# Spreading the pooling input tiles over the state-space steps of a hybrid encoder, with three late angle buffers and VectorE's gate rows at the head of a step

**Trace summary.** One profiled execution on the slowest core, in us unless ns is written; L12 is line 12 of the kernel. 1 busy time (PEld: TensorE's weight loads), 2 busy tenths in 40 slices (PEclk: granted clock), 3 DMA queues, 4 the chain that ended last, 5 costly groups with the idle time before them and its releaser, 6 DMA issues.

```text
span 2473.1 us, 35291 instructions; the slowest of 8 cores (2453.8 to 2473.1 us)
## 1 busy us (share of the span) xinstructions
PE 2304.5 (93%) x11549; PEld 1091.0 (44%) x11549; DVE 1560.7 (63%) x2161; ACT 1173.6 (47%) x1647; POOL 271.8 (11%) x445
## 2 busy tenths in 40 slices
PE   5768779999999999999999888999999999999998
PEld 3324454444444443444444445444444444444544
DVE  6775785788876676765564576778887642333333
ACT  5755645677722422442356655676662330334021
POOL 3140010111112001000000011111102100000000
PEclk8879889999999999999999999999999999999999
DMA  8895584434268357555858666343426744343651
GB/s 253 254 240 113 147 186 107 107 68 110 54 159 186 117 117 163 129 106 107 196 112 203 119 166 152 90 109 78 98 54 188 176 99 77 63 77 60 145 103 69
DMA packets 170962, 318.78 MB, mean 129 GB/s; under 512 B 42840, under 2 KB 90784, under 8 KB 165152
## 3 DMA queue, kind: packets, MB, share of 16 engines
q0 software_dynamic: 58432, 161.77, 33.9%
q1 hardware_dynamic: 110048, 150.56, 20.5%
q10 hardware_dynamic: 2304, 4.20, 0.5%
HBM read 361.18 MB, written 68.26 MB: 174 GB/s over the span
## 4 chain that ended last, share of the span: by engine, by line
PE 75%; DVE 8%; DMA 6%; issue 5%; ACT 5%; SPq 1%; POOL 0%; DVEq 0%; ACTq 0%; POOLq 0%
PE ps L1068 17%; PE ps L1086 16%; PE ps L983 12%; PE ps L999 6%; PE ps L1032 4%; PE ps L967 4%; PE ps L856 2%; PE ps L851 2%; PE ps L842 2%; DVE arena L1987 1%; DMA arena<-x 1%; PE ps L962 1%; PE ps L797 1%; DMA arena<-wout 1%; DMA angscr<-arena 1%
## 5 line engine op out<-in xcount | busy, mean ns | idle before, releaser
L983 PE MATMUL ps<-arena 128*128 128x512 bf16 x2048 | 483.6, 378 | 2.4 <-ACT arena L1432 1.3
L1068 PE MATMUL ps<-arena 128*128 128x512 bf16 x2048 | 449.8, 380 | 8.3 <-DVE arena L2217 8.3
L1086 PE MATMUL ps<-arena 128*128 128x512 bf16 x2048 | 449.5, 378 | 0.0
L1569 ACT ACTIVATE arena<-ps 128x512 f32<-128x512 f32 x256 | 152.8, 599 | 404.7 <-PE ps L1068 387.5
L1068 PEld LDWEIGHTS ps<-arena 128*128 128x128 bf16 x2048 | 199.2, 98 | 251.4 <-issue 14.3
L2217 DVE SCALAR_TENSOR_TENSOR arena<-ps,arena 128x512 bf16<-128x512 f32 x256 | 176.4, 691 | 207.0 <-ACT arena L1569 201.3
L983 PEld LDWEIGHTS ps<-arena 128*128 128x128 bf16 x2048 | 198.0, 97 | 246.2 <-issue 6.7
L1086 PEld LDWEIGHTS ps<-arena 128*128 128x128 bf16 x2048 | 198.5, 97 | 236.3
L1432 ACT ACTIVATE arena<-ps,arena 128x512 f32<-128x512 f32 x256 | 174.4, 689 | 229.7 <-PE ps L983 223.1
L999 PE MATMUL ps<-arena 128*128 128x512 bf16 x1024 | 262.5, 378 | 3.4 <-DVE arena L2028 2.7
L2238 DVE SCALAR_TENSOR_TENSOR arena<-ps,arena 128x512 f32<-128x512 f32 x128 | 96.2, 751 | 244.2 <-PE ps L1086 244.2
(11 more groups left out here) (256 smaller groups left out, 2983.6 us busy)
## 6 DMA issues: line engine op xcount, KB each, us to landing
arena<-adat POOLq DMA_DIRECT2D x80, 512.0 KB, 5.5
arena<-wff POOLq DMA_DIRECT2D x32, 1024.0 KB, 10.7
arena<-wff POOLq DMA_DIRECT2D x64, 512.0 KB, 9.8
arena<-angscr SPq DMA_DIRECT2D x128, 128.0 KB, 5.2
arena<-wgate POOLq DMA_DIRECT2D x64, 256.0 KB, 4.3
arena<-xscr SPq DMA_DIRECT2D x16, 1024.0 KB, 6.1
xscr<-arena SPq DMA_DIRECT2D x6, 2048.0 KB, 13.2
arena<-x SPq DMA_DIRECT2D x16, 512.0 KB, 8.1
```

The costliest lines, as they stand in the source:

```text
L983: mm = pe.matmul(gate_bank(t), lhsT=B.wgb[w % 2][:, kc, :], rhs=B.hT[:, kc, tt * 512:(tt + 1) * 512], start=kc == 0, stop=kc == 7)
L1068: mm = pe.matmul(banks[2 + g % 3], lhsT=B.w1b[fi % 2][:, kc, fc % 4 * 128:(fc % 4 + 1) * 128], rhs=B.h2[:, kc, t2 * 512:(t2 + 1) * 512], s ...
L1086: mm = pe.matmul(banks[5 + o % 2], lhsT=w2[:, fc, :], rhs=B.f1[:, fc, t2 * 512:(t2 + 1) * 512], start=fc == 0, stop=fc == 15)
L1569: act.activation(out=B.fsq[g % 2], in_=banks[2 + g % 3], func=AF.Square).then_inc(f_act.sem, f_act.mark(l, g))
```

**Old kernel.**

- median of three runs: 2473.67 us (2470.56 to 2731.85)
- profiled execution: 2474.79 us, span 2473.1 us (core 3, the slowest)
- granted TensorE clock, both dies: 0.977
- TensorE busy: 2304.5 us, 93%
- VectorE busy: 1560.7 us, 63%
- ScalarE busy: 1173.6 us, 47%
- chain that ended last: TensorE 75%, VectorE 8%, DMA 6%, issue 5%, ScalarE 5%
- layer 0, 200 to 220 us: TensorE busy 18.06 of 20 us, VectorE 6.45
- layer 0, 240 to 260 us: TensorE 15.61, VectorE 1.62
- layer 0, 300 to 320 us: TensorE 11.58 at a granted clock of 0.67, VectorE 18.79
- layer 0, 320 to 340 us: TensorE 12.97 at 0.82, VectorE 18.65
- layer 0, 360 to 380 us: TensorE 20.00, VectorE 4.86

**Computes.**

```
h = rmsnorm(x, norm1_g[l]) * (1.0 + sc1) + sh1
z = h @ w_in[l]
zp, zs, zr, zg, zm = jnp.split(z, SPLITS, axis=-1)
ya = pool_mixer(zp, ...)    # window means minus token, a linear map of each group, a scale
yb = ssm_mixer(zs, ...)     # B: x = B u; h = scan(a, x) in both directions; y = Re(C h) + D u; GLU
yc = rglru_mixer(zr, zg, ...)
yd = gmlp_mixer(zm, ...)    # D: see below
merged = sum_k(sigmoid(h @ w_gate + b_gate)_k * (y_k @ w_branch_k))
x = x + g1 * (merged @ w_out[l])
x = x + g2 * (square(relu(h2 @ w_ff1[l])) @ w_ff2[l])

def gmlp_mixer(z, norm_g, w_s, b_s):
    u, v = jnp.split(jax.nn.gelu(z), 2, axis=-1)
    v = rmsnorm(v, norm_g)
    vc = v.reshape(Bsz, L // 128, 128, GMLP_GROUPS, GMLP_GC)
    sv = jnp.einsum('gqp,bnpgc->bnqgc', w_s, vc) + b_s.T[None, None, :, :, None]
    return u * sv.reshape(Bsz, L, W_GMLP)
```

**Patch.** In layer 0 twelve of the pooling input tiles stood between the first three states, and four in the last steps of the table making, with `wp` before them; the mix loop started at step 3. Now only `gu` is made among the tables; `wp` and `utok` 0 stand in step 0, and the other fifteen `utok` are spread over steps 1 to 11. `gv` moves from steps 1, 2 and 5 to 8 into steps 3 to 5 and 7 to 10, and `sv` 8 to 15 into steps 11 to 13, three at most in a step. The `gv` 0 to 7 that were in steps 1 and 2 by the table ran after all of `utok`. The folded pooling weights of layer 0 go to another place, which is free only after the last tables (`a_k` of quarter 3), and the transfers of layer 0 are queued in another order. VectorE makes part of the next quarter's tables before it reads the kernel coefficients of the present one. In both layers VectorE makes the `vn` of the next step before the unit of this step, where it made them after the unit and the `sv` products. Layer 1's angles, made during the MLP, get a third buffer.

```diff
--- before.py
+++ after.py
@@ -241,7 +241,7 @@
     B.Cst = [A.bf16(16 * 128).rearrange("p (n m) -> p n m", n=16) for _ in range(2)]
     B.kst = [A.bf16(128).rearrange("p (g h) -> p g h", g=8) for _ in range(2)]
     prep_end = A.top
-    B.angs = [B.BTo.rearrange("p n m -> p (n m)")[:, i * 1024:(i + 1) * 1024] for i in range(2)]
+    B.angs = [B.BTo.rearrange("p n m -> p (n m)")[:, i * 1024:(i + 1) * 1024] for i in range(3)]
     A.top = scr
     B.ssc = A.f32(192).rearrange("p (i n) -> p i n", i=3)
     B.par = [A.f32(64) for _ in range(6)]
@@ -269,7 +269,7 @@
     B.wgu = [w_buf(), wgu1]
     B.wpo = [w_buf(), wpo1]
     B.wpot = [B.wpo[l].rearrange("p k n -> p (k n)").rearrange("p (g n) -> p g n", g=4) for l in range(DEPTH)]
-    B.wpf = [first_sq.bitcast(BF16).rearrange("p (k n) -> p k n", k=8), wgu1]
+    B.wpf = [wgu1, wgu1]
     assert A.top <= x_top + 9216
 
 
@@ -537,10 +537,12 @@
         def fill_at(l, k):
 
             if l == 0:
-                gv = {1: (0, 1, 2, 3), 2: (4, 5, 6, 7)}.get(k, range(2 * k - 2, 2 * k) if 5 <= k < 9 else ())
-                sv = range(2 * k - 10, 2 * k - 8) if 5 <= k < 9 else range(2 * k - 12, 2 * k - 10) if 10 <= k < 14 else ()
+                if k == 0:
+                    return [("wp", n) for n in range(8)] + [("utok", 0)]
+                gv = range(3 * k - 9, min(3 * k - 6, 8)) if 3 <= k < 6 else range(2 * k - 6, 2 * k - 4) if 7 <= k < 11 else ()
+                sv = range(2 * k - 12, 2 * k - 10) if 6 <= k < 10 else range(3 * k - 25, min(3 * k - 22, 16)) if 11 <= k < 14 else ()
                 po = range(4 * k - 52, 4 * k - 48) if 13 <= k < 17 else ()
-                ut = ()
+                ut = {1: (1, 2, 3), 2: (4, 5, 6), 5: (7,), 6: (8, 9), 7: (10,), 8: (11,), 9: (12,), 10: (13,), 11: (14, 15)}.get(k, ())
             else:
                 if k < 2:
                     return [("gu", n) for n in (range(4, 12), range(12, 16))[k]]
@@ -553,8 +555,7 @@
             pools = [("po", n) for n in po]
             return [("gv", n) for n in gv] + [("utok", n) for n in ut] + pools + [("sv", n) for n in sv]
 
-        first_at = [[("gu", n)] + ([("wp", n - 8)] if n >= 8 else []) for n in range(16)] + [[("utok", n)] for n in range(16)]
-        first_fills = [f for fills in first_at for f in fills]
+        first_fills = [("gu", n) for n in range(16)]
         fills_of = [([("gu", n) for n in range(4)] if l > 0 else []) + [f for k in range(17) for f in fill_at(l, k)] for l in range(DEPTH)]
         fill_no = [{f: i for i, f in enumerate(fills)} for fills in fills_of]
 
@@ -572,10 +573,16 @@
         def first_out(u):
             return ang_out[u % 2] if u < 6 or 10 <= u < 12 else ang_out[2 + (u - 6) % 6]
 
+        def late_at(u):
+            return u % 4 % 3
+
+        def quarter_out(P, l, q):
+            for u in range(4 * q + 1, 4 * q + 4):
+                P.wait_ge(ang_out[late_at(u)], l, u)
+
         def angles_out(P, l):
             if l > 0:
-                P.wait_ge(ang_out[0], l, 14)
-                P.wait_ge(ang_out[1], l, 15)
+                quarter_out(P, l, 3)
                 return
             for u in range(10, 16):
                 P.wait_ge(first_out(u), 0, u)
@@ -757,14 +764,9 @@
                 pe_zs(P, 0, tt)
             for s in range(8, 32):
                 pe_prep(P, 0, s // 8, s % 8)
-                for fill in first_at[s - 12] if s >= 12 else []:
-                    pe_fill(P, 0, *fill)
+                if 12 <= s < 28:
+                    pe_fill(P, 0, *first_fills[s - 12])
             pe_state(P, 0, 0)
-            for i in range(20, 32):
-                pe_fill(P, 0, *first_at[i][0])
-                if i in (21, 24):
-                    pe_state(P, 0, i // 3 - 6)
-            pe_output(P, 0, 0)
 
         def pe_late_sum(P, tt):
             P.wait_ge(r_sq, 1, 0, tt)
@@ -802,9 +804,9 @@
         def pe_mix(P, l):
 
             for k in range(18):
-                if (0 if l > 0 else 2) < k < 16:
+                if 0 < k < 16:
                     pe_state(P, l, k)
-                if (2 if l > 0 else 4) < k < 17 and k % 2 == 1:
+                if 2 < k < 17 and k % 2 == 1:
                     pe_output(P, l, k // 2 - 1)
                 for kind, n in fill_at(l, k) if k < 17 else []:
                     pe_fill(P, l, kind, n)
@@ -831,8 +833,9 @@
                 before = fills_of[l][no - 2]
                 P.wait_ge(p_dve if before[0] == "sv" else p_act, l, *before)
             elif l == 0:
-                P.wait_ge(p_act, 0, "utok", 15)
+                P.wait_ge(p_act, 0, "gu", 15)
                 P.wait_ge(a_bt, 0, 3, 7)
+                P.wait_ge(a_k, 0, 3)
             else:
                 P.wait_ge(f_dve, 0, "x", 63)
                 P.wait_ge(r_rt, 1, 0, 3)
@@ -1210,14 +1213,9 @@
                             act_angle_out(P, u - 1)
                 if s == 12:
                     P.wait_ge(zs_out, 0, 3)
-                for fill in first_at[s - 12] if s >= 12 else []:
-                    act_fill(P, 0, *fill)
+                if 12 <= s < 28:
+                    act_fill(P, 0, *first_fills[s - 12])
             act_states(P, 0, 0)
-            for i in range(20, 32):
-                act_fill(P, 0, *first_at[i][0])
-                if i in (21, 24):
-                    act_states(P, 0, i // 3 - 6)
-            act_output(P, 0, 0)
 
         def act_front(P, l):
             R = B.s_rms[l]
@@ -1299,18 +1297,17 @@
                 if q > 0 and i == 0:
                     P.wait_ge(bt_out, l, q - 1)
                 if q > 0 and i == 0 and l > 0:
-                    P.wait_ge(ang_out[0], l, 4 * q - 2)
-                    P.wait_ge(ang_out[1], l, 4 * q - 1)
+                    quarter_out(P, l, q - 1)
                 act.activation(out=B.BTo[:, 2 * i:2 * i + 2, :], in_=pb[i % 2][:, 0:384].rearrange("p (n m) -> p n m", n=2), func=AF.Copy).then_inc(a_bt.sem, a_bt.mark(l, q, i))
 
         def act_late_sine(P, l, u):
             q = u // 4
             P.wait_ge(a_fr, l, u)
-            if u % 4 >= 2:
-                P.wait_ge(ang_out[u % 2], l, u - 2)
+            if u % 4 == 3:
+                P.wait_ge(ang_out[0], l, u - 3)
             else:
                 P.wait_ge(bt_out, l, q)
-            P.e.activation(out=B.angs[u % 2], in_=B.tv[1], func=AF.Sin, scale=B.turnsc[:, u % 2:u % 2 + 1]).then_inc(a_sin.sem, a_sin.mark(l, u))
+            P.e.activation(out=B.angs[late_at(u)], in_=B.tv[1], func=AF.Sin, scale=B.turnsc[:, u % 2:u % 2 + 1]).then_inc(a_sin.sem, a_sin.mark(l, u))
 
         def act_late_near(P, l, u):
             P.wait_ge(a_tx, l, u)
@@ -1408,7 +1405,7 @@
                     act.activation(out=B.ssq[:, n - 7:n + 1], in_=B.ssq[:, n - 7:n + 1], func=AF.Sqrt, bias=B.epsc[:, 0:1], scale=1.0 / 512).then_inc(p_act.sem, p_act.mark(l, "rms", n // 8))
             elif kind == "wp":
                 if l == 0:
-                    P.wait_ge(h_ok, 0, 0, 3)
+                    P.wait_ge(a_k, 0, 3)
                 else:
                     P.wait_ge(p_mm, 1, "gu", 15)
                 act.activation(out=B.wpf[l][:, n, :], in_=bank, func=AF.Copy).then_inc(p_act.sem, p_act.mark(l, "wp", n))
@@ -1686,8 +1683,20 @@
                 pass
             dve_prep(P, 0, 1, "c")
             dve_zs_first(P, 3, 3)
-            for s in range(11, 32):
-                dve_prep(P, 0, s // 8, s % 8)
+            for q in range(1, 4):
+                for s in (3, 4, 5):
+                    dve_prep(P, 0, q, s)
+                if q < 3:
+                    dve_prep(P, 0, q + 1, "b")
+                    ahead = dve_prep_parts(P, 0, q + 1, 1)
+                    next(ahead)
+                    next(ahead)
+                dve_prep(P, 0, q, 7)
+                if q < 3:
+                    for _ in ahead:
+                        pass
+                    dve_prep(P, 0, q + 1, 2)
+                    dve_prep(P, 0, q + 1, "c")
 
         def dve_front(P, l):
             def zs(i):
@@ -1937,6 +1946,9 @@
 
         def dve_mix(P, l):
             for k in range(17):
+                for kind, n in fill_at(l, k + 1) if k < 15 else []:
+                    if kind == "sv":
+                        dve_vn(P, l, n)
                 if k > 0:
                     dve_unit(P, l, k - 1)
                 if k == 16:
@@ -1949,9 +1961,6 @@
                         if n >= 2:
                             P.wait_ge(yd_out[n % 2], l, n - 2)
                         P.e.tensor_tensor(out=B.ydst[n % 2], in0=fill_bank(l, "sv", n).rearrange("p (g q) -> p g q", g=4), in1=B.guT[:, :, n * 128:(n + 1) * 128], op=ALU.mult).then_inc(p_dve.sem, p_dve.mark(l, "sv", n))
-                for kind, n in fill_at(l, k + 1) if k < 15 else []:
-                    if kind == "sv":
-                        dve_vn(P, l, n)
 
         def dve_vn(P, l, n):
             dve = P.e
@@ -2518,7 +2527,7 @@
             if s >= 9:
                 u = 4 * q + s - 9
                 P.wait_ge(a_sin, l, u)
```

(20 more changed lines are left out.)

**Forecast.** The prediction took VectorE to end last where the change acts. From 2473.7 us it took 3 us off for layer 0 and added 8 to 10 for layer 1: about 2479 us, between 2463 and 2491.

**Outcome.** The kernel now needs 1.2% more time.

The changed kernel took 2502.09 us (median; 2501.06 at the lowest) against 2473.67 us before. The ratio is 1.0121, with a 95% interval of 1.0107 to 1.0135: about 30 us slower. In the profiled execution the slowest core spans 2500.5 us at a granted TensorE clock of 0.970; before it was 2473.1 us at 0.973.

A forecast was written before the change was run, and what follows sets the result against it.

The forecast's parts named there:

- VectorE ends last where the change acts: Where the change acts, VectorE was taken as the engine that ends last; in layer 0 its last unit ended near 360.8 us.
- Layer 0 starts earlier: Start of layer 0: tables end 8 to 10 us sooner, first roots at about 246 us, 18 to 21 us gained.
- The waits for roots: Layer 1: rows wait for roots twice, roots come no sooner, and the 6.1 us unit now comes behind each wait.
- the size of layer 1's loss: Layer 1: 6.1 us lost at each of two waits for roots, about 10 us in all after small slack.
- Layer 0 about 3 us ahead: Layer 0 as a whole: most of the 18 to 21 us gain given back, leaving it about 3 us ahead.
- the second roots: Layer 0: the second set of roots comes a step-length late for VectorE, about 6 us.
- The waits for a store: Layer 0: sets of three gate products meet a store wait, 5.52 us in layer 1; 8 us charged for two sets.
- The third angle buffer: Layer 1's angles, made under a MLP that TensorE bounds: the buffer is worth nothing.
- The way to the other side: Tables end 12 us sooner, no store waits in layer 0; layer 0 gains 16 us, layer 1 loses 5: about 2463 us.

**Why the prediction was wrong.**

The prediction had 2479 us, 5 us more than before, between 2463 and 2491. The kernel took 2502.09 us, a ratio of 1.0121 (1.0107 to 1.0135), about 30 us more.

**The main cause.** VectorE makes the gate's normalised rows for the next step ahead of this step's state-space unit, and there they wait for work that the other engines do in this same step, with a unit of 6.1 us held behind the wait. With the rows alone put back behind the unit, the changed kernel took 2466.98 us, a ratio to before of 0.9964 (0.9946 to 0.9983). So the place of the rows costs about 39 us (1.0121 less 0.9964 of 2474 us), and the rest of the change together gains about 9 us. With the rows alone moved ahead in the old kernel the time was 2492.34 us, 20 us more, all of it in layer 1. The cost is spread over both layers about evenly: with the rows put back, the stretch from the first to the last unit falls from 170.0 to 151.0 us in layer 1 (149.4 before the change), and from 169.4 to 146.0 us in layer 0.

**VectorE ends last where the change acts.** Right as far as it was tried: TensorE's work did not change (2304.5 and 2306.3 us busy), and moving VectorE's rows alone moved the time. But after the change neither engine is full there: between 320 and 340 us TensorE is busy for 6.22 and VectorE for 14.26 of 20 us (12.97 and 18.65 before), as each waits for the other.

**Layer 0 starts earlier.** The prediction let the tables end 8 to 10 us sooner; the median over the cores is 11.4 us (205.4 to 194.0 us). It put the fifth unit (unit 4) at about 247 us instead of 267. On the slowest cores it starts at 255.5 us instead of 267.4, on the median core at 249 instead of 262. This term was too large by about 7 us. The trace shows what stands there: VectorE waits 5.00 us for the inputs of its second unit and 8.33 us for the angles of the unit before unit 4, and TensorE reaches the gate's matmuls (L854) before their weights have come (timeline of TensorE, slowest core, after the change):

```profile
229.98 7.85 PE L854 MATMUL ps<-arena 128*128 128x512 bf16 x24 [6.38 <-DMA arena<-win]
```

On this core the load of these weights took 21.5 us to land and the loads of those angles 14.8 to 16.5 us, while the 16 DMA engines were busy almost throughout (a share of 0.96 or more in each 5 us from 218 to 238 us). What each of these waits costs was not tried.

**The waits for roots.** These are the square roots that ScalarE takes once after the first eight and once after the last eight of the gate's tiles (`gv`), and that VectorE needs for the rows. Right in mechanism and, in layer 1, in size. The prediction said that the roots come no sooner and that a unit of 6.1 us no longer runs while VectorE waits, twice in layer 1. In layer 1 the distance from the first unit to the first roots is 34.8 us before and after, while the wait goes from 11.87 to 22.84 us. With only the two sets of rows that open on the roots put back behind the unit, layer 1's stretch shrank by 12.8 us, twice 6.1 and a little, and the kernel took 2472.79 us. ScalarE's part in it is short (its timeline in layer 0 after the change, slowest core):

```profile
301.73 0.60 ACT L1398 ACTIVATE arena<-ps 128x512 f32<-128x512 f32 x1 [0.33 <-PE ps L854]
302.42 0.63 ACT L1402 ACTIVATE arena<-arena 128x512 f32<-128x512 f32 x1
302.96 0.18 ACT L1402 ACTIVATION_READ_ACCUMULATOR arena<-arena 128x1 f32 x1
303.22 1.28 ACT L1405 ACT_TABLE_LOAD   x1
304.51 0.30 ACT L1405 ACTIVATE arena<-arena 128x8 f32<-128x8 f32 x1
```

VectorE waits 6.85 us for these second roots of layer 0. From the start of the last gate tile's copy to the end of the roots are 3.1 us, 1.28 of them the load of the table for the square root. The Trainium skill, "ScalarE: Activation LUTs", section "What ACT_TABLE_LOAD costs", states about 1283 ns for such a load, and the trace agrees. The page adds about 1380 ns for a drain at each such switch; these rows do not agree with that, as the load begins 0.08 us after the instruction before it ends, and the roots begin 0.01 us after the load. The rest of the 6.85 us is mostly the matmuls of the last two gate tiles, 3.65 us from 297.93 us, which TensorE reaches only in this step; the second of them needs a bank that VectorE frees with its last product of the step before, at 298.07 us.

**The step that failed: the size of layer 1's loss, and a wait that the sum did not have.** "6.1 us lost each time, about 10 us in all" stood for 20.6 us, of which the roots are 12.8 us, about what was said. The missing term is the wait for a row buffer. There are four, so row n can be written only after the `sv` matmuls of row n-4 (the gate's position mixing, which TensorE does on each row) have read its buffer. Where a step has two rows, those matmuls belong to the step before. Where steps have three (rows 8 to 10 and 11 to 13), rows 12 and 13 need the `sv` matmuls of rows 8 and 9, and these `sv` matmuls stand in TensorE's program of the very step at whose head VectorE now wants to write. TensorE comes to them behind an output tile, which needs the unit that VectorE has just ended, and behind two pooling tiles. VectorE waits 7.56 us in layer 0 and 7.48 us in layer 1, with its next unit held back (and 1.94 us more in layer 1, where row 15 needs row 11 in the same way). About 1.7 us of the wait is TensorE's clock: after 9.25 us of idling it made that output tile in 3.88 us at a granted clock of 0.50 (1.2 GHz), and the one before in 2.20 us at 1.00 (2.4 GHz). TensorE then waits too, as its third `sv` tile needs a bank that VectorE's product frees only behind that unit (timeline of TensorE, layer 0, slowest core, after the change; L864 is the first matmul of an `sv` tile, L1963 VectorE's product):

```profile
321.93 0.38 PE L864 MATMUL ps<-arena 128*128 128x512 bf16 x1 [0.50 <-ACT arena L1392]
...
330.23 0.59 PE L864 MATMUL ps<-arena 128*128 128x512 bf16 x1 [7.69 <-DVE arena L1963]
```

With only the sets from row 11 on put back, layer 1's stretch shrank by 9.3 us, and the kernel took 2490.88 us. That is the term: 12.8 us for the roots and 9.3 us for the buffers when each is put back alone, 19.0 us when both are, where the prediction had 10 us for all.

The same program order makes both kinds of wait. The Trainium skill, "PSUM — Partial Sum Buffer", section "Engine vs sequencer instructions", states that the queues of ScalarE, VectorE and GpSimd are strictly first in, first out. This case's traces agree: in none of the waits of 22.84, 7.56 and 7.48 us does VectorE take the unit behind it, though in layer 1 the same unit runs ahead of the wait as soon as the program has it there.

**Layer 0 about 3 us ahead.** Wrong in sign: its last unit ends 11.5 us later on the slowest cores (372.3 for 360.8 us). About half of the miss is the smaller gain at the start. The other half is what comes behind: from the start of unit 4 to the end of the last unit layer 0 takes 23.4 us longer on the slowest cores (93.5 to 116.9 us), where the prediction gave back 15 to 18 us. It had about 6 us for the second roots and none for the row buffers. In this layer the two kinds of wait do not split as in layer 1: putting back only the sets that wait for roots gave 17.8 us, only the sets from row 11 on 5.5 us, both together 23.4. The traces show where the first number comes from for the most part: with the sets that wait for roots put back, the wait for a row buffer in layer 0 fell to 3.14 us on every core, from 7.4 to 8.1 us, so about 5 of the 17.8 us are buffer wait, and what remains, about 13 us, is what the roots cost in layer 1. The waits for a store that the prediction charged with 8 us are 3.1 us on the slowest core.

**The spread itself.** With the rows behind the unit in the changed kernel, layer 0's stretch is 146.0 us, where it was 144.9 us before, with the pooling tiles in a lump. So spreading the tiles shortened nothing between the first unit and the last. What the change gains there is the earlier start, 12 us at the first unit (211.2 to 199.2). How much of it is the lighter table stage and how much VectorE's new order in it was not separated.

**The third angle buffer.** The prediction gave it nothing. The stretch between layer 0's last unit and layer 1's first is 998 us on the quickest cores before and after, which fits. The median falls from 1002.3 to 998.0 us, but with the rows alone moved ahead in the old kernel, which has two angle buffers, it is 1000.0 us, so nothing of it can be laid to the buffer. It was not tried alone.

**The way to the other side.** The prediction's strongest doubt was a faster kernel, at 2463 us, and its upper bound allowed 17 us of loss. The doubt was laid on the wrong side, since the count of waits at the new place of the rows was not complete.

**What to carry to other kernels.**

When an instruction moves ahead of other work in an in-order engine's program, list every wait it has, the buffer it writes as well as the data it reads, and find for each the step in which the other engine meets it. If that lies in the same step, the moved instruction holds back all behind it: here 6.1 us of ready work for each wait on data and 5.5 to 9.3 us in a layer for the buffers, 39 us in all. A step with three of a thing and four buffers is a different case from one with two, and putting back one kind of set at a time separates most of the two costs.

**What was not expected of the hardware.**

Nothing in the instructions' own times: a unit takes 6.1 us, a pair of rows 1.41 us and a table load 1.28 us before and after. The surprise is in the transfers at the start of layer 0: eight small loads of the state-space coefficients, issued in 7.09 us before (from 219.60 us), took 18.03 us to issue after the change (from 217.91 us), on the same queue, while the gate's weights came in. Two of the eight took most of it, 7.17 and 6.18 us; the longest before took 3.47 us. The angles of unit 4 went out behind them. The angles for which VectorE waited 8.33 us had gone out ahead of them; there the landing was slow, 14.8 to 16.5 us, where the median of such loads over the whole kernel is 3.7 us. These rows are the queue of SyncE on the slowest core, first before and then after:

```profile
219.60 7.09 SPq L2565 DMA_DIRECT2D arena<-kscr  x8
```

```profile
217.91 18.03 SPq L2574 DMA_DIRECT2D arena<-kscr  x8
```

What made the issue slower was not tried.
